# A hybrid decoder layer on one core: query, key and value columns projected first, prompt attention between the remaining weight parts

### What does this kernel compute?

```
z = rmsnorm(x) @ w_in                        # 2048 x 6200
# columns of z: conv 3x512 | q 1024 | kv 1536 | gates 48 | mLSTM q, k, v, o 4x512 | 8
y_a = short gated convolution                # from the conv columns
y_b = sigmoid-gated sum of compressed, selected-block and window attention
y_c = mLSTM, 4 heads                         # from the last columns
x = x + concat(y_a, y_b, y_c) @ w_out        # 2048 x 2048
x = x + peer(rmsnorm(x))                     # q = x @ wq; per token 8 heads x 16 experts:
                                             #   sum_k g_k * gelu(x . u[e_k]) * v[e_k]
y = rmsnorm(x)
```

### What was edited?

Four things are changed together.

1. The columns of w_in are loaded in the order `Z_ORDER`: columns 3 to 8 first (q, k, v and the attention's gates), then the others.
2. After these six, PE goes into the attention of the prompt tile. `fill()` puts one weight part (of the remaining 24) at each of 22 places there: one before and one after the q and k transposes, four in the compressed branch, two in each unit; the last two parts and the tail follow. ACT stores the columns between its own steps (`z_out`). The scores now have one pair of banks, the z columns of the second half two banks.
3. The scratch tiles move out of the ring, so w_out needs no `v_uy`; but the convolution's input (`conv_input`), the output gate and the mLSTM's q and k come after the last z column. The gates of tile 0's experts (`gates(0)`) too move behind the attention.
4. In tile 1 DVE takes tile 0's u rows in 48 steps (`paced`) that now reach through the attention: 24 before it, 22 within, 2 behind. No v row is taken in tile 1's attention: `V_MID` moves 16 of tile 0's v rows to the end, behind the u rows of tile 2.

"..." marks lines left out of the diff.

```diff
-V_MID = [64, 128]
+V_MID = [48, 112]
...
 
-        PP = mem(R_RING, 2048).rearrange("p (u g n) -> p u g n", u=2, g=4)
-        PPT = mem3(R_RING + 2048, 2, 512)
-        PCM, PCT = mem(R_RING + 3072, 256), mem(R_RING + 3328, 256)
-        VBD = mem3(R_RING + 3584, 2, 512)
-        KC = mem3(R_RING + 4608, 2, 16)
-        OTMP = mem(R_RING + 4640, 256)
-        CREP = mem3(R_RING + 4896, 2, 128)
+        PP = mem(R_H + D, 2048).rearrange("p (u g n) -> p u g n", u=2, g=4)
+        VBD = mem3(R_X, 2, 512)
+        PPT = mem3(R_TEMP + 3584, 2, 512)
+        PCM, PCT = mem(R_TEMP + 4608, 256), mem(R_TEMP + 4864, 256)
+        OTMP = mem(R_TEMP + 5120, 256)
+        CREP = mem3(R_TEMP + 5376, 2, 128)
...
 
+        Z_ORDER = (3, 4, 5, 6, 7, 8, 1, 2, 0, 9, 10, 11)
+        Z_FIRST = 6
...
             last.then_inc(t_pc, 1)
+            fill()
             pe.wait_ge(v_pck, 5 * t + 5)
...
             last.then_inc(t_pcs, 1)
+            fill()
             pe.wait_ge(v_pcp, t + 1)
...
             last.then_inc(t_pct, 1)
+            fill()
             pe.wait_ge(v_pct, t + 1)
...
-                if n >= 2:
-                    pe.wait_ge(v_um, NU * t + n - 1)
+                if n:
+                    pe.wait_ge(v_um, NU * t + n)
                 for g in range(GRP):
-                    out = ps[:, 2 * (n % 2) + g // 2, (g % 2) * 256:(g % 2) * 256 + w]
+                    out = ps[:, g // 2, (g % 2) * 256:(g % 2) * 256 + w]
...
+            fill()
             pe.wait_ge(v_pcy, 2 * t + 2)
             unit_scores(0)
             for n, (br, kv) in enumerate(UNITS):
                 if n + 1 < NU:
                     unit_scores(n + 1)
+                fill()
                 pe.wait_ge(a_ue, 4 * (NU * t + n) + 4)
                 for kt in range(t + 1):
                     for g in range(GRP):
                         last = nc.tensor.transpose(ps[:, 4 + kt, g * P:g * P + P], PP[:, n % 2, g, kt * P:kt * P + P], ident)
                     last.then_inc(t_ut, 1)
+                fill()
                 pe.wait_ge(a_ut, UT0[t] + (t + 1) * (n + 1))
                 if n >= 2:
                     pe.wait_ge(v_uy, NU * t + n - 1)
...
-                    with sp.Fori(1, NFULL) as i:
+                    for i in range(NFULL):
                         for s in range(NSLOT):
-                            sp.wait_ge(w_used, i * NSLOT + (W0[t] + s - 3))
-                            sp.dma_start(RING[:, s], w_part(w_in, i, s)).then_inc(w_slot[s], 16)
+                            if i:
+                                sp.wait_ge(w_used, W0[t] + i * NSLOT + s - 3)
+                            sp.dma_start(RING[:, s], w_part(w_in, Z_ORDER[i], s)).then_inc(w_slot[s], 16)
...
-                if t < 2:
-                    sp.wait_ge(v_uy, NU * t + NU)
...
+                    def z_part(i, s):
+
+                        if i < Z_FIRST:
+                            banks = (4 + i % 4, i % 4)
+                            pe.wait_ge(a_z, 13 * t + i + 1)
...
+                        elif t == 0:
+                            banks = (2 + i % 2,)
+                            pe.wait_ge(a_z, 4 + max(i - 1, Z_FIRST))
+                        else:
+                            banks = (2, 3)
+                            pe.wait_ge(a_z, 13 + 4 + i)
+                            pe.wait_ge(a_zs, 4 + i)
+                        if i < NFULL:
+                            pe.wait_ge(w_slot[s], 4 * W0[t] + 16 * i + 16)
+                        else:
+                            pe.wait_ge(w_tail, 16 * t + 16)
+                        for bank, lhs, m in zip(banks, (XT, XTS), (P, 64)[:t + 1]):
+                            for k in range(KS * s, KS * s + KS) if i < NFULL else range(KT):
+                                w, n = (RING[:, s, k - KS * s, :], WC) if i < NFULL else (TAILW[:, k, :], TAIL)
+                                last = nc.tensor.matmul(ps[0:m, bank, 0:n], lhs[:, k, 0:m], w, start=(k == 0), stop=(k == KT - 1))
+                        last.then_inc(w_used if i < NFULL else z_done, 1)
+
+                    filled = [0]
+
+                    def fill():
+
+                        z_part(Z_FIRST + filled[0] // NSLOT, filled[0] % NSLOT)
+                        filled[0] += 1
+
+                    for i in range(Z_FIRST):
+                        for s in range(NSLOT):
+                            z_part(i, s)
+                    fill()
+                    pe.wait_ge(a_z, 13 * t + 4 + Z_FIRST)
+                else:
+                    pe.wait_ge(ld_z, 16)
...
+                if t < 2:
+                    fill()
+                pe.wait_ge(v_qk, 9 * t + 9)
+                if t == 2:
+                    sample_nsa(pe)
+                else:
+                    prompt_nsa(pe, t, fill)
+                    while filled[0] < NSLOT * (NFULL - Z_FIRST):
+                        fill()
+                    z_part(NFULL, 0)
                     pe.wait_ge(a_z, 13 * t + 17)
                     if t:
...
+                    pe.wait_ge(v_uy, NU * t + NU)
+                mlstm_qk()
...
-                    pe.wait_ge(v_uy, NU * t + NU)
...
+                def z_out(i):
+
+                    c = Z_ORDER[i] if i < NFULL else NFULL
+                    o, w = c * WC, WC if i < NFULL else TAIL
+                    banks = (4 + i % 4, i % 4) if i < Z_FIRST else (2 + i % 2,) if t == 0 else (2, 3)
+                    act.wait_ge(w_used, W0[t] + 4 * i + 4) if i < NFULL else act.wait_ge(z_done, t + 1)
+                    nc.scalar.copy(z[r, o:o + w], ps[r, banks[0], 0:w]).then_inc(a_z, 1)
...
+                    if t:
+                        if i:
+                            act.wait_ge(st_z, 16 * i)
+                        nc.scalar.copy(STAGE[rows(2), 0:w], ps[rows(2), banks[1], 0:w]).then_inc(a_zs, 1)
+                        act.wait_ge(a_zs, i + 5)
+                        act.dma_start(z_rows[:, o:o + w], STAGE[rows(2), 0:w]).then_inc(st_z, 16)
...
+                    for i in range(Z_FIRST):
+                        z_out(i)
+                    act.wait_ge(a_z, 13 * t + 4 + Z_FIRST)
...
                 if t < 2:
-                    mlstm_qk()
-
                     act.wait_ge(v_pcm, t + 1)
                     nc.scalar.activation(PCM, PCM, ACT.Exp, scale=SCALE).then_inc(a_pce, 1)
+                    z_out(Z_FIRST)
...
+                        if n % 2 == 0:
+                            z_out(Z_FIRST + 1 + n // 2)
                         if n + 1 < NU:
                             unit_exp(n + 1)
+                    z_out(NFULL - 1)
+                    z_out(NFULL)
+                    act.wait_ge(a_z, 13 * t + 17)
+                    out_gate()
+                    if t:
+                        gelu_exp(0)
+                    mlstm_qk()
...
+                paced_at = [0]
+
+                def paced(n=1):
+
+                    for i in range(paced_at[0], paced_at[0] + n if t == 1 else 0):
                         dve.wait_ge(w_used, W0[1] + max(i - 2, 0))
                         take(3 if i % 3 else 2)
-                    gates(0)
+                    paced_at[0] += n
+
+                paced(NSLOT * Z_FIRST)
...
+                def conv_input():
+
+                    if t < 2:
+                        dve.wait_ge(a_z, 13 * t + 17)
+                    if t == 0:
+                        own(nc.vector.memset(ZERO2, 0.0))
+                    dve.sem_inc(v_u, 1)
+                    nc.vector.tensor_tensor(z[r, CC:CC + 512], z[r, CC:CC + 512], z[r, CH:CH + 512], ALU.mult).then_inc(v_u, 1)
...
                 if t < 2:
+
+                    paced()
...
                     nc.vector.tensor_tensor(s3, s3, bc(cmx.unsqueeze(2), [P, HEADS, 16]), ALU.subtract).then_inc(v_pcm, 1)
+                    paced()
                     dve.wait_ge(a_pce, t + 1)
                     nc.vector.tensor_tensor(s3, s3, bc(k_("cmpone%d" % t).unsqueeze(1), [P, HEADS, 16]), ALU.mult).then_inc(v_pcp, 1)
                     dve.wait_ge(v_pcp, t + 1)
+                    paced()
                     own(nc.vector.reduce_sum(csm, s3, AX))
                     own(nc.vector.tensor_scalar(csm, csm, 1e-30, None, ALU.max))
...
                     for n, (br, kv) in enumerate(UNITS):
                         if n + 1 < NU:
                             unit_mask(n + 1)
-                        if t:
-                            take(1)
+                        paced()
                         dve.wait_ge(a_ue, 4 * (NU * t + n) + 4)
...
                         y = Y[:, YB + kv * 256:YB + kv * 256 + 256]
                         nc.vector.tensor_tensor(y, y, OTMP, ALU.add).then_inc(v_uy, 1)
                         dve.wait_ge(v_uy, NU * t + n + 1)
-                        if t:
-                            take(1)
+                        paced()
+                    paced(W_IN - paced_at[0])
+                    conv_input()
+                    if t:
+                        gates(0)
...
 
             take(COLS[2])
             gates(2)
```

(1 more changed line is left out.)

94 lines of the change are left out of this document (29 added, 65 removed).

### Where does the old version spend its time?

How to read it: one execution, slowest core, us unless ns; L and a number is a source line. 1 busy time by engine, 2 the same in 40 slices (tenths; PEclk the granted TensorE clock), 3 DMA queues, 4 the chain that set the end, 5 groups by cost and what they waited for, 6 DMA issues and landing times.

```text
span 2991.6 us, 20196 instructions
## 1 busy us (share of the span) xinstructions
PE 1589.8 (53%) x6113; PEld 1000.0 (33%) x6113; DVE 2028.7 (68%) x2732; ACT 265.1 (9%) x552; POOL 1101.0 (37%) x644
## 2 busy tenths in 40 slices
PE   7988867688887874705667777225487000000000
PEld 3445562232225643704556555102186000000000
DVE  0024277666665866684777777586448999999998
ACT  1012110000001201001111122100010000000000
POOL 0000003233340223122334333223222688888885
PEclk9986988999997577857878888656755555555555
DMA  8953759999993779957999999757977899999997
GB/s 273 304 176 113 240 204 381 414 412 411 413 411 136 263 268 386 345 197 275 394 387 407 401 390 382 247 203 269 369 302 278 362 422 422 422 422 422 422 422 313
DMA packets 267344, 992.94 MB, mean 332 GB/s; under 512 B 31218, under 2 KB 60599, under 8 KB 183433
## 3 DMA queue, kind: packets, MB, share of 16 engines
q0 software_dynamic: 92160, 671.13, 55.3%
q1 hardware_dynamic: 174072, 319.40, 30.6%
q10 hardware_dynamic: 1040, 1.59, 0.1%
HBM read 980.73 MB, written 19.77 MB: 334 GB/s over the span
## 4 chain that ended last, share of the span: by engine, by line
PE 35%; DMA 23%; POOL 16%; DVE 14%; issue 5%; SPq 4%; ACT 2%; DVEq 0%; ACTq 0%; POOLq 0%
POOL arena L1674 16%; PE ps L733 12%; DMA arena<-in_w_in_dram 9%; DMA arena<-in_cache_nsa_kv_dram 6%; PE ps L792 5%; DMA arena<-in_peer_v_dram,arena 4%; PE ps L907 4%; DVE arena L1147 3%; PE ps L366 3%; SPq L571 2%; PE ps L369 2%; DMA arena<-in_peer_wq_dram 2%; SPq L572 2%; PE ps L507 1%; DVE arena L1225 1%
## 5 line engine op out<-in xcount | busy, mean ns | idle before, releaser
L1674 POOL DMA_INDIRECT arena<-in_peer_u_dram,arena x320 | 485.5, 1517 | 1188.2 <-DVE arena L1144 693.6
L1144 DVE CUSTOM_DVE_ANT_0 arena<-arena 128x2048 bf16<-128x2048 f32 x320 | 733.2, 2291 | 232.1 <-DMA arena<-in_peer_u_dram,arena 176.7
L1674 POOL DMA_INDIRECT arena<-in_peer_v_dram,arena x320 | 615.3, 1923 | 671.4 <-DVE arena L1147 447.8
L1147 DVE SCALAR_TENSOR_TENSOR arena<-arena 128x2048 f32<-128x2048 f32 x296 | 695.8, 2351 | 85.1 <-DMA arena<-in_peer_v_dram,arena 45.1
L733 PE MATMUL ps<-arena 128*128 128x512 f32 (+1 forms) x1152 | 540.5, 625 | 95.6 <-DMA arena<-in_w_in_dram 78.2
L733 PEld LDWEIGHTS ps<-arena 128*128 128x128 f32 (+1 forms) x1152 | 201.0, 181 | 433.9 <-issue 331.2
L907 PE MATMUL ps<-arena 128*128 128x128 f32 (+1 forms) x1536 | 233.1, 330 | 16.2 <-DMA arena<-in_peer_wq_dram 16.2
L907 PEld LDWEIGHTS ps<-arena 128*128 128x128 f32 x1536 | 231.4, 245 | 17.7 <-DMA arena<-in_peer_wq_dram 16.9
L792 PE MATMUL ps<-arena 128*128 128x512 f32 (+1 forms) x384 | 189.1, 650 | 23.8 <-DMA arena<-in_w_out_dram 23.6
L366 PE MATMUL ps<-arena 128*128 128x128 f32 x512 | 75.8, 322 | 171.1 <-DMA arena<-in_cache_nsa_kv_dram 171.1
L366 PEld LDWEIGHTS ps<-arena 128*128 128x128 f32 x512 | 74.3, 237 | 174.1 <-DMA arena<-in_cache_nsa_kv_dram 174.1
(11 more groups left out here) (330 smaller groups left out, 1624.9 us busy)
## 6 DMA issues: line engine op xcount, KB each, us to landing
arena<-in_w_in_dram SPq DMA_DIRECT2D x96, 1024.0 KB, 8.7
arena<-in_w_out_dram SPq DMA_DIRECT2D x48, 1024.0 KB, 7.5
arena<-in_peer_wq_dram SPq DMA_DIRECT2D x48, 1024.0 KB, 5.8
arena<-in_cache_nsa_kv_dram SPq DMA_DIRECT2D x128, 384.0 KB, 8.8
arena<-in_cache_nsa_kv_dram SPq DMA_DIRECT2D x128, 128.0 KB
arena<-in_state_win_kv_dram SPq DMA_DIRECT2D x32, 256.0 KB, 21.9
out_s_win_dram<-in_state_win_kv_dram SPq DMA_DIRECT2D x1, 8064.0 KB
arena<-in_peer_u_dram,arena POOLq DMA_INDIRECT x320, 10.4
```

The lines of the kernel that those rows point to most:

```text
L1144: nc.vector.tensor_tensor_reduce(out=PROD, in0=rows_in, in1=H[t], scale=1.0, scalar=0.0, op0=ALU.mult, op1=ALU.add, accum_out=DOTS[:, c:c ...
L1147: nc.vector.scalar_tensor_tensor(out=ACC[t], in0=rows_in, scalar=GG[:, t, c:c + 1], in1=ACC[t], op0=ALU.mult, op1=ALU.add).then_inc(g_used, 1)
L1674: nc.gpsimd.indirect_dma_start(BUF[SLOT[p]], None, tables[kind], bass.IndirectOffsetOnAxis(EIDX[:, t, c:c + 1].bitcast(U32), 0)).then_inc( ...
```

### What were the times without the change?

| what | value |
|---|---|
| time, median of 3 runs | 2996.72 us (2995.86 to 2999.71) |
| profiled execution, its own time | 2993.38 us |
| its span | 2991.6 us |
| busy share | PE 53%, DVE 68%, POOL 37%, ACT 9% |
| moved by DMA | 992.94 MB, mean 332 GB/s |

### What was expected?

DMA was taken to bound most stages, PE tile 0's projection, and latency chains the attentions. Gains of 26.5 (tile 0) and 71.2 us (tile 1) less 39.6 at the end gave 58.1 us, so 2939 us, range 2908 to 2980.

### What happened to the run time?

The kernel now needs 2.5% less time.

The changed kernel takes 2922.51 us (median of 4 runs, 2920.62 to 2927.45) against 2996.61 (median of 4, 2995.86 to 2999.71): a ratio of 0.9753, 95% interval 0.9736 to 0.977. It is 74 us faster, where 58 were forecast. Two later series gave the same kernel 2928.07 and 2926.39 us, ratios 0.9742 and 0.9764. The profiled execution took 2923.23 us with a span of 2921.4, 70.2 us less than the 2991.6 of before. Since the forecast was added up from rows of a profiled execution, these 70.2 us are held against its 58.1.

A forecast was written before the change was run, and what follows sets the result against it.

The forecast's parts named there:

- The forecast case: Whole kernel: a time of 2925 to 2955 us, given a chance of 0.50.
- Tile 0: First z matmul to first w_out matmul: 249.5 us falls to 223.0, a gain of 26.5 us, by bounds 31 to 5.
- the end by clock: Tile 0's attention on PE: if every microsecond scaled with the clock, 54.2 us busy would become 28.7; 33 was taken.
- Tile 1, to the last store: Sixth column's store to the last store: 250 us, from PE's 238.5 plus 12; ends 225 and 280.
- the coupling: Tile 1's compressed branch: DVE's steps come later behind groups of takes at four places, 3 us each, 12 in all.
- the row that I had borrowed from tile 2: Takes between attention steps there run at DMA share 0.93, 364 GB/s; at that rate tile 1's half plus tail takes 250 us.
- rival 2: Tile 1's second half: gathers starve behind DVE's steps, 280 us instead of 250, kernel 2969 us; chance 0.23 (2955 to 2990).
- rival 1: Tile 1's second half: DMA alone bounds it, 225 us instead of 250, kernel 2914 us; chance 0.17 with larger gains.
- Behind the last store: Tile 1, last store to first w_out matmul: SP's steps and w_out's arrival take 22 us; longer would show the forecast wrong.
- The end: After tile 2's last u gather: 16 more v gathers at 2.475 us each, unhidden because DMA bounds there, cost 39.6 us.
- Rival 3: Tile 1's second half: PE stays at 1.2 GHz, 455 us instead of 250, kernel 3144 us; chance 0.07 with other large waits.
- The rule weighed in the prediction: Tile 1's second half: short bursts between DMA waits could keep PE at its slow clock; the trace's 0.93 spoke against it.

The follow-up runs named there:

- only_tile0: The changed kernel, but with only tile 0's attention laid between weight parts; tile 1 takes all its columns first: 3017.08 us, 1.0044 of the original.
- only_tile1: The changed kernel, but with only tile 1's attention laid between weight parts; tile 0 takes all its columns first: 2951.0 us, 0.9852 of the original.
- v_moved: The original kernel with only the 16 v gathers of tile 1's attention moved behind tile 2's last u gather: 3041.19 us, ratio 1.0148.
- after_again: The changed kernel, unaltered, run again beside later experiments on their chip: 2928.07 us, 0.9742 of the original.
- after_third: The changed kernel, unaltered, run a third time as yardstick on the chip of the last experiments: 2926.39 us, 0.9764 of the original.
- less_pe: The changed kernel without the sample rows' products of two weight parts in each of tile 1's last six full columns: 2917.78 us, 0.9748 of the original.
- w_out_first: The changed kernel with SP loading norm weights first, then one w_out part before the stores and one behind the convolution's store: 2906.85 us, 0.9688 of the original.

### Why was the prediction right?

**Direction and case.** The forecast case came true in its mechanism, and the measured time lies just below its own range (2925 to 2955), within the range of 2908 to 2980. only_tile0, only_tile1 and v_moved show the three terms separately. They do not separate what PE's weight parts between the steps do in tile 1 from what the u takes reaching into the attention do.

**Tile 0: 220.1 us for 223.0.** The last column is stored 201.1 us after the first z matmul, for 206.4. I had taken 33 us for PE's attention, between 28.7 (all of it scales with the clock) and 54.2; by the stretch attention and waits now take 31 us together, 28 of them PE's: the end by clock was right. Behind the store it is 19.0 us for 16.6.

**Tile 1, to the last store: 243.4 us for 250.** Two terms are off. PE's work is 234.1 us for 238.5; in after_again and after_third it is 232.6 and 226.9, at clocks of 0.96 and 0.99, and the stretch 244.6 and 237.8. And the coupling was mis-sized: I added 4 x 3 = 12 us for the compressed branch's steps on DVE behind groups of takes. PE's waits for those steps sum to 4.0 us (1.3, 0.9 and 1.8; 6.6 and 5.7 in the other two traces), of 9.3 us that PE is idle in the whole stretch. Another 3.0 us, the same in all three traces, and 1.7 in tile 0 come from the single pair of banks for scores, which I had put at nothing because the next scores come two parts later. That holds from the third unit on. The second unit's scores stand right behind the first's (order on PE: scores, scores, one part), and now wait for its mask. Here too PE has the most, DMA's 0.93 and 360 GB/s are the row that I had borrowed from tile 2, and DVE has 188.7 us for 189. With the stretch at 243.4 us neither rival 2 (280) nor rival 1 (225) was the case, and less_pe shows that not even relief of PE leads to rival 1: its columns end at 227 us with the gathers still out.

**Behind the last store: 24.4 us for 22.** I had named a stretch longer than 22 us as a sign of being wrong, and this sign came (24.8 and 28.6 us in the two later traces), though the 2.4 us change little in the sum. I had also named the wait of PE for w_out, about 10 us per tile, and it is there (12.3, 9.1). What I did not see is that the order in SP's queue decides it: w_out_first takes it away. The convolution's store took 12.2 us for 6.5 in before. Four v gathers that POOL issues from 892.9 to 902.3 us are beside it now, at a DMA share of 0.84 for 0.52; that they are the cause is likely but not shown.

**The end: -39.1 for -39.6.** 16 x 2.475; by adding (2.42) and by taking away (2.46) the price stands.

**Rival 3**, PE at 1.2 GHz: the clock is 0.95 over the second half, 0.99 in tile 0. It is lowest, 0.90, in the first 85 us, which hold nearly all of PE's waits (8 of 9 us), and in less_pe, where 30 of 227 us are idle, it is still 0.90: the waits did not bring it near 0.5. The rule weighed in the prediction was not put to a test. The pattern that the Trainium skill, "TensorE: Matmul & The Clock Gate", section "HAM oscillation — how this bites in real kernels", describes, short bursts between waits for DMA, did not arise here: PE is busy 96% of this stretch.

**The remainder.** 70.2 - 58.1 = 12.1 us: 0.8 at the start, 2.9 in tile 0, 3.7 up to the sixth column, 4.2 in tile 1, 0.5 at the end. The 3.7 us lie in stages that the change does not touch: 421.0 us in before, but 418.1 in v_moved, which does not differ from before up to there, 420.2 in only_tile1, and 417.3, 418.7 and 416.1 in three traces of after. Most of it can be scatter between executions. To these 12.1 us the medians add 4 (74.1 for 70.2 in the span). All five differences fall on one side, 7 us of them by mis-sized terms and 5 by what can be scatter; that is why 2922.5 lies just outside 2925 to 2955.

### What carries over to other kernels?

A stage of small dependent steps, which leaves PE idle for a quarter of its time and at half its clock, is worth laying between large products of independent work, where there is room for both (here one pair of banks and other scratch tiles): it then added 31 us in place of 72.6. Reckon the merged stage as the longest of the engines' sums, with a few us for the places where small steps still stand directly behind one another. Then look at what stood behind the old stage's end: short transfers and their order in one queue, hidden until then, become bare. Putting a small load in front, one weight part before the stores and one behind them was worth a quarter of the whole change again, while four parts ahead of the small load gave nothing by the medians; which of the two differences matters is not shown. Work that is displaced from a gap to a stage bounded by DMA costs all of its time there.
